# Bringing the memory tokens of a two-block network in through short DRAM runs and VectorE 32x32 transposes instead of TensorE transposes

## The chip, the cores and the metric

One core of one Trainium2 chip runs the whole program. The metric is the device time of one execution in microseconds (us). The kernel before has a median of 956.63 us over three runs (956.61 to 956.69). Everything below that is said of a place in the program comes from one profiled execution of it.

## What is computed

Two residual blocks over 256 tokens of width 1024, in float32. The first has a feed-forward, a mixer and a second feed-forward ("f2u" and "f2d" are the kernel's names of its up and down half); the second block has its own mixers, a cross attention over 256 memory tokens, and a feed-forward. The change touches only how the memory tokens get into the chip for the cross attention:

```python
mn = rms_norm_2(mem, norm_mem[l])                       # mem: 256 tokens x 1024
xkv = (mn @ xa_w_kv[l]).reshape(b, mem.shape[1], 2, XA_HEADS, XA_HEAD_DIM)
xk = rms_norm_2(xkv[:, :, 0], xa_k_norm[l])
xv = xkv[:, :, 1]
```

TensorE contracts over partitions, so the product `mn @ xa_w_kv` needs the memory with its 1024 features along the partitions (eight groups of 128) and the 256 tokens along the free axis. In DRAM a token is one row of 1024 numbers.

## The kernel before

**Work and staging.** All weights go through TensorE as a high and a low part: a weight slab (8 chunks of 128x256 for most stages, 11 in the down halves of the feed-forwards) is loaded from DRAM by the SP queue into one of two `raw` buffers, ScalarE rounds it into `wh` (`split_hi`, L464), VectorE takes the rest into `wl` (`split_lo`, L483), and TensorE multiplies three times (high x high, high x low, low x high; `product`, L798). Activations are split in the same way (`ah`/`al`, `hh`/`hl`, `mo`/`mlo` and so on). A slab of 8 chunks is 48 matmuls of 128x256, and a slab of 11 chunks is 66. In PSUM there are two accumulators `acc` (L) and six side banks `part` (Q).

**Order.** Each engine has its own program written out by hand, and semaphores join them. The SP queue issues the loads in slab order; the load of slab s waits until `wl` of slab s-2 is done (L505 and L591), because it overwrites that slab's `raw` buffer. ScalarE's split of slab s waits for its landing and for TensorE's last use of slab s-2. All these loads are on one DMA queue, q1.

**The memory.** After the four loads of the stage "wo" (the last projection of the first block's mixer) the SP queue waits for `m_num` 3 and issues one load of the whole memory, 1 MB, into `memraw` (L619): tokens on partitions, each row of 4 KB one run. Then come the loads of f2u, first the gate slab, then the up slab. Much later, in f2d, the memory is used:

- TensorE, after the second slab of the first output group of f2d, waits for the load and transposes 16 pieces of 128x128 into the banks Q[2] to Q[5] (`memory_in`, L1092, whose instructions stand at L936).
- ScalarE squares the two halves of `memraw` for the norm (`memory_hi`, L1746) and later writes `mo`, the high part of the gained memory, out of the banks (L1752).
- VectorE makes `e7` from the sums of squares (`memory_lo`, L2519) and later `mlo`, the low part (L2525).

**Around the start of f2u.** VectorE runs, in this order: `split_lo` of the third slab of wo and later of the fourth, the addition of each wo result into `xT` (L2199), the low halves `al` of the next input (L2048), `split_lo` of the first f2u slab, and so on. ScalarE interleaves `split_hi` (L464), the high halves `ah` (L1466) and squares for the norm n3 (L1468). ScalarE then takes the square root (`std`, L1492), and VectorE the reciprocal (L2070) and the first scaled result `sil` (L2111), which frees the accumulator for the third f2u slab.

The memory's space: `memraw` lies behind the f2u hidden tiles, `mo` lies where `sigo` was and `mlo` where the first half of `gate` was; `gate` is last read when `mg` reaches 4, after the fourth slab of the stage "pm".

Of the kernel before, what the change touches and what calls it, by code (L numbers as in the profile page):

```python
# [18 lines left out]
P = 128  # L19
# [50 lines left out]
def shared_signals():  # L70

    kinds = [
        ("norm", ("hi", "lo"), (4, 4), [(f"n{k}", 1) for k in (1, 2, 3, 5, 6, 8)]),
        ("norm", ("sq", "ps", "ss"), (4, 3, 1), [(f"n{k}", 1) for k in (2, 3, 5, 6, 8)]),
        ("norm", ("sd", "rs"), (1, 1), [(f"n{k}", 1) for k in (1, 2, 3, 5, 8)]),
        ("norm", ("rc", "sp"), (1, 1), [(f"n{k}", 1) for k in (1, 2, 5)]),
        ("norm", ("hs",), (1,), [(f"n{k}", 1) for k in (3, 8)]),
        ("softmax", ("mx", "ex", "sc", "tp", "pt", "pv", "yo"), (4, 4, 1, 1, 1, 1, 1), [("at", 8), ("ml", 4), ("xa", 2)]),
        ("ff", ("hh", "hl", "si", "sr"), (1, 1, 1, 1), [("f1u", FP), ("f2u", FP), ("f3u", FP)]),
    ]  # L80
    found = {}
    for kind, signals, each, stages in kinds:
        for sig, n in zip(signals, each):
            base = 0
            for st, units in stages:
                found[f"{st}_{sig}"] = (f"{kind}_{sig}", base)
                base += n * units

    chains = {
        "mixer2_dve": [("e7", 1), ("mem_lo", 4), ("kpe", 1), ("la_lo", 1), ("rho2", 1), ("kv_e", 1), ("kv_rd", 1), ("akv", 1),  # L90
                       ("rho7", 1), ("k_ss", 4), ("k_ms", 1), ("eq", 1), ("kt", 1), ("qt", 1), ("gl_cum", 2),
                       ("gl_d", 1), ("q_ss", 4), ("q_ms", 1), ("gl_am", 2), ("gl_S", 3), ("gl_ss", 2), ("gl_ms", 1),
                       ("gl_y", 2), ("e6", 1), ("xq_y", 2), ("xf_ms", 1)],
        "mixer2_act": [("mem_sq", 2), ("mem_hi", 4), ("la_sq", 1), ("mem_sd", 1), ("kpe_sq", 1), ("kv_sd", 1), ("lq_sq", 1),
                       ("k_sq", 4), ("gl_zr", 1), ("q_sq", 4), ("k_sd", 1), ("gl_l", 3), ("q_sd", 1), ("gl_e", 3), ("gl_ketok", 1),
                       ("sog", 1), ("gl_sq", 2), ("gl_sd", 1), ("xf_sd", 1)],
        "mixer2_pe": [("mem_ps", 4), ("kv_ps", 1), ("uk_ps", 3), ("gl_z", 1), ("uq_ps", 3), ("kq_T", 8),
                      ("gl_keT", 1), ("gl_att", 1), ("gl_dS", 3), ("gl_o", 2), ("go_T", 2), ("xq_ss", 2)],
    }
    for sem, order in chains.items():  # L100
        base = 0
        for sig, n in order:
            found[sig] = (sem, base)
            base += n
    return found
# [28 lines left out]
def build(nc, A, consts, out):  # L134
# [5 lines left out]
    with ctx:  # L140
        def sb(name, shape, dt=f32, scope=ctx):
            return scope.enter_context(nc.sbuf_tensor(name, shape, dt))
# [10 lines left out]
        def signal(name, count):  # L153

            return S(name), SHARED.get(name, (name, 0))[1] + count
# [113 lines left out]
                cl = sb("cl", [P, DC, T], f32r, scope=s2)  # L269

        mo = sb("mo", [P, DC, T], f32r)
        mlo = sb("mlo", [P, DC, T], f32r)

        with ExitStack() as sc:
            hh = sb("hh", [P, FC, T], f32r, scope=sc)
            hl = sb("hl", [P, FC, T], f32r, scope=sc)
            sil = sb("sil", [P, 512], scope=sc)
            hid = sb("hid", [P, 512], scope=sc)
            with ExitStack() as s2:
                gpad = sb("gpad", [P, 2, T + 2], scope=s2)  # L280
                gcv = sb("gcv", [P, 512], scope=s2)
                vraw = sb("vraw", [P, 2, P], scope=s2)
            with ExitStack() as s2:
                memraw = sb("memraw", [P, TB, D], scope=s2)

        with ExitStack() as sc:
            with ExitStack() as s1:
# [202 lines left out]
        def _(sp):  # L490
# [125 lines left out]
            many("pm", A["w_proj_mlstm"][0].rearrange("(k p) c -> p k c", p=P), 0)  # L616
            many("wo", A["w_out"][0].rearrange("(k p) c -> p k c", p=P), 0)
            sp.wait_ge(*signal("m_num", 3))
            sp.dma_start(memraw[:, :, :], A["mem_2"][0].rearrange("(b p) c -> p b c", p=P)).then_inc(S("mem_in"), 16)  # L619
            feed_forward("f2u", "f2d", A["ffn2_w_gate"][0], A["ffn2_w_up"][0], A["ffn2_w_down"][0])  # L620
            s0 = SLAB0["w2"]
            load(s0, 0, win2[:, :, J_CKV:J_CKV + 160], "pe")
# [26 lines left out]
        def _(pe):  # L649
# [439 lines left out]
            by_pairs("pm", "mo", bh, bl)  # L1089
            by_pairs("wo", "mg", ch, cl)  # L1090

            def memory_in(q, r):  # L1092
                if (q, r) == (0, 1):
                    pe.wait_ge(*signal("mem_in", 16))
                    transpose_in(memraw, "mem_ps", Q[2:6])

            feed_forward("f2u", "f2d", "n3", between=memory_in)


            def key_sums():  # L1100
# [358 lines left out]
        def _(act):  # L1459
# [279 lines left out]
            def memory_hi(q):  # L1739

                if q == 0:
                    act.wait_ge(*signal("mem_in", 16))
                    for b in range(TB):
                        if b:
                            act.wait_ge(*signal("mem_sq", b))
                        A_(stmp[:, :, :].rearrange("p a t -> p (a t)"), memraw[:, b, :], ACT.Square, scale=1.0 / 32,  # L1746
                           accum_out=ms7[:, b:b + 1]).then_inc(S("mem_sq"), 1)
                elif q < 3:
                    for j in (2 * q - 2, 2 * q - 1):
# [284 lines left out]
        def _(dve):  # L2034
# [480 lines left out]
            def memory_lo(q):  # L2515

                if q == 0:
                    dve.wait_ge(*signal("mem_sq", 2))
                    V.tensor_scalar(e7[:, :], ms7[:, 0:2], EPS, EPS, ADD, MUL).then_inc(S("e7"), 1)  # L2519
                elif q < 3:  # L2520
                    for j in (2 * q - 2, 2 * q - 1):
                        dve.wait_ge(*signal("mem_hi", j + 1))
# [517 lines left out]
```

## Time and profile before

| | |
|---|---|
| median of 3 runs | 956.63 us (956.61 to 956.69) |
| the profiled execution's own time | 956.85 us |
| its span, first to last instruction | 955.1 us |
| granted TensorE clock, mean | 1.000 |
| DMA on queue q1, share of 16 engines' span | 56.2% |

The span is the time between the first and the last instruction, so 1.75 us of the execution's own time lie around it. The profile's DMA share counts the time of packets on 16 DMA engines; since packets overlap on an engine, a short window can show over 100%. TensorE's matmuls are pipelined: one of 128x256 is shown with 0.28 us but a new one starts every 0.113 us, so its rate is read from starts.

### The profile page before, as it was taken

To read this page: it belongs to the slowest core of one execution; us is meant where nothing else is said; L and a number is where in the kernel's file an instruction comes from. 1 tells how busy PE (TensorE), PEld (TensorE's weight loads), DVE (VectorE), ACT (ScalarE), POOL (GpSimd) and SP (SyncE) were. 2 spreads that over 40 slices of the span, in tenths; PEclk is the share of its full clock that TensorE was granted. 3 is DMA by queue.
4 is the path that set the end of the run, shared out by engine and by line. 5 is a ranking of instruction groups with operands and counts; after the bars stand their busy time and mean duration, and the time that the engine had idled before them with its cause. 6 is when DMAs were issued, how large, how long until landed. Compare 5 with 4: busy or idle time off the path is not lost.

```text
span 955.1 us, 20476 instructions
## 1 busy us (share of the span) xinstructions
PE 950.9 (100%) x8278; PEld 937.9 (98%) x8278; DVE 695.5 (73%) x1090; ACT 537.5 (56%) x783; POOL 128.8 (13%) x87
## 2 busy tenths in 40 slices
PE   9999999999999999999999999999999999999998
PEld 9999999999999999999999999999999999999998
DVE  5767666477879968878676666588698898887752
ACT  6554454355558964456544464587676674555541
POOL 0111111010026100002111112310002021222100
DMA  8775575555454453575566665355245355655861
GB/s 266 233 229 178 184 249 184 178 167 181 150 193 152 134 175 118 192 261 180 181 206 189 222 211 182 95 166 177 90 149 168 126 177 178 214 181 178 259 203 66
DMA packets 169168, 172.42 MB, mean 181 GB/s; under 512 B 5749, under 2 KB 167055, under 8 KB 168975
## 3 DMA queue, kind: packets, MB, share of 16 engines
q1 hardware_dynamic: 168270, 170.70, 56.2%
q8 instruction: 48, 0.79, 0.4%
q10 hardware_dynamic: 832, 0.79, 0.3%
q14 instruction: 18, 0.14, 0.0%
HBM read 170.42 MB, written 1.06 MB: 180 GB/s over the span
## 4 chain that ended last, share of the span: by engine, by line
PE 99%; DMA 0%; DVE 0%; ACT 0%; SPq 0%; issue 0%
PE acc L798 88%; PE part L848 1%; PE acc L848 1%; PE part L890 1%; PE part L914 1%; PE acc L671 1%; PE part L1204 1%; PE part L900 1%; PE part L936 0%; DMA xraw<-in_x 0%; PE part L1194 0%; PE part L1227 0%; PE part L1013 0%; PE part L1413 0%; PE part L1214 0%; PE part L1081 0%
## 5 line engine op out<-in xcount | busy, mean ns | idle before, releaser
L464 ACT ACTIVATE wh<-raw 128x1024 fp32r<-128x1024 f32 (+2 forms) x291 | 316.2, 1112 | 269.0 <-PE acc L798 114.0
L483 DVE TENSOR_TENSOR wl<-raw,wh 128x1024 fp32r<-128x1024 f32 (+2 forms) x292 | 389.9, 1374 | 48.2 <-ACT wh L464 47.6
L798 PE MATMUL acc<-ah,wh 128*128 128x256 f32 x1504 | 415.2, 279 | 0.0
L798 PE MATMUL acc<-al,wh 128*128 128x256 f32 x1504 | 409.3, 277 | 0.0
L798 PE MATMUL acc<-ah,wl 128*128 128x256 f32 x1496 | 406.3, 277 | 0.0
L798 PEld LDWEIGHTS acc<-ah,wh 128*128 128x128 f32 x1504 | 282.1, 188 | 3.3 <-issue 2.5
L798 PEld LDWEIGHTS acc<-al,wh 128*128 128x128 f32 x1504 | 280.4, 188 | 0.0
L798 PEld LDWEIGHTS acc<-ah,wl 128*128 128x128 f32 x1496 | 278.1, 188 | 0.1
L2966 POOL TENSOR_TENSOR sil<-sil,rstd 128x512 f32<-128x512 f32 x32 | 57.9, 1809 | 302.5 <-ACT sil L1537 211.1
L798 PE MATMUL acc<-hh,wh 128*128 128x256 f32 x352 | 97.3, 277 | 0.0
L798 PE MATMUL acc<-hh,wl 128*128 128x256 f32 x352 | 97.2, 276 | 0.0
L798 PE MATMUL acc<-hl,wh 128*128 128x256 f32 x352 | 97.2, 276 | 0.0
L2947 POOL TENSOR_TENSOR sq<-sq 128x512 f32<-128x512 f32 x15 | 28.8, 1919 | 312.4 <-ACT sq L1468 256.2
L798 PEld LDWEIGHTS acc<-hh,wh 128*128 128x128 f32 x352 | 66.1, 188 | 0.0
L798 PEld LDWEIGHTS acc<-hl,wh 128*128 128x128 f32 x352 | 66.1, 188 | 0.0
L798 PEld LDWEIGHTS acc<-hh,wl 128*128 128x128 f32 x352 | 66.1, 188 | 0.0
L2142 DVE TENSOR_TENSOR hid<-acc,sil 128x512 f32<-128x512 f32 x33 | 22.8, 691 | 43.4 <-PE acc L798 26.4
L2111 DVE TENSOR_TENSOR sil<-acc,rstd 128x512 f32<-128x512 f32 x22 | 15.2, 691 | 30.3 <-PE acc L798 30.2
L798 PE MATMUL acc<-wh,ah 128*128 128x256 f32 x128 | 36.7, 286 | 0.1
L798 PE MATMUL acc<-wh,hh 128*128 128x256 f32 x132 | 36.4, 276 | 0.0
L798 PE MATMUL acc<-wh,hl 128*128 128x256 f32 x132 | 36.4, 276 | 0.0
L798 PE MATMUL acc<-wl,hh 128*128 128x256 f32 x132 | 36.4, 276 | 0.0
(476 smaller groups left out, 1555.8 us busy)
## 6 DMA issues: line engine op xcount, KB each, us to landing
raw<-in_ffn_w_down SPq DMA_DIRECT2D x24, 1408.0 KB, 6.4
raw<-in_w_in SPq DMA_DIRECT2D x33, 1024.0 KB, 5.3
raw<-in_ffn_w_gate SPq DMA_DIRECT2D x32, 1024.0 KB, 5.3
raw<-in_ffn_w_up SPq DMA_DIRECT2D x32, 1024.0 KB, 5.3
raw<-in_w_out SPq DMA_DIRECT2D x8, 1024.0 KB, 5.1
raw<-in_w_proj_attn SPq DMA_DIRECT2D x4, 1024.0 KB, 5.4
raw<-in_w_proj_mlstm SPq DMA_DIRECT2D x4, 1024.0 KB, 5.7
raw<-in_xa_w_kv SPq DMA_DIRECT2D x4, 1024.0 KB, 5.1
```

The lines of the kernel that those rows point to most:

```text
L464: nc.scalar.activation(wh[:, slot, a * nw:b * nw], raw[:, slot, a * nw:b * nw], ACT.Copy).then_inc(S("w_hi"), 1)
L483: nc.vector.tensor_tensor(wl[:, slot, a * nw:b * nw], raw[:, slot, a * nw:b * nw], f(wh[:, slot, a * nw:b * nw]), SUB).then_inc(S("w_lo"), 1)
L671: ins = mm(o[:, m * T:(m + 1) * T], *three[q], start=first and k + m + q == 0, stop=last and k == 7 and m == 1 and q == which[-1], skip_gr ...
L798: ins = mm(dst, a, b, start=st and q == 0, stop=en_ and q == sweep[-1], skip_group_check=True)
L848: ins = mm(banks[m][:, 0:T], a, b, start=r + k + q == 0, stop=r == 1 and k == 10 and q == 2, skip_group_check=True)
L890: ins = mm(Q[hh_ % 2][:, (hh_ // 2) * 256:(hh_ // 2) * 256 + w], q, k, start=True, stop=True, skip_group_check=True)
L900: ins = nc.tensor.transpose(Q[2 + b][:, hh_ * P:(hh_ + 1) * P], prob[:, u % 2, hh_, b * P:(b + 1) * P], ident)
L914: ins = mm(bank[lo:hi, o0:o0 + P * len(hs)], v, x, start=b == 0 and o0 == 0, stop=b == units[u] - 1, skip_group_check=True)
L2111: V.tensor_tensor(gdst, two_t(L[n % 2][:, :]), factor, MUL).then_inc(free_sem(n), 1)
L2142: V.tensor_tensor(hid[:, :], L[(n + 1) % 2][:, :], sil[:, :], MUL).then_inc(free_sem(n + 1), 1)
L2947: G.tensor_tensor(sq[:, 0, :], sq[:, 0, :], sq[:, j, :], ADD).then_inc(S(st + "_ps"), 1)
L2966: G.tensor_tensor(two_t(sil[:, :]), two_t(sil[:, :]), factor, MUL).then_inc(S(up + "_sr"), 1)
```

## The change

The memory is loaded twice. `memrow` is what `memraw` was (tokens on partitions, 4 KB runs), but lies where `mlo` will be, and serves only ScalarE's squares. Its load now waits for `mg` 4 as well. `mem32` is new: four loads, one for each j of 0 to 3, fill partitions 32j to 32j+31. Partition 32j+c holds, for each of the 8 chunks k and 8 token groups a, the 32 features 128k+32j to 128k+32j+31 of token 32a+c. Each of these is a run of 128 bytes in DRAM; there are 32 x 8 x 8 = 2,048 in a load and 8,192 in the four. VectorE then transposes 32x32 blocks, straight into the banks Q[2] to Q[5], with four instructions of 128x512. The 16 TensorE transposes go.

```diff
--- before.py
+++ after.py
@@ -94,7 +94,7 @@
         "mixer2_act": [("mem_sq", 2), ("mem_hi", 4), ("la_sq", 1), ("mem_sd", 1), ("kpe_sq", 1), ("kv_sd", 1), ("lq_sq", 1),
                        ("k_sq", 4), ("gl_zr", 1), ("q_sq", 4), ("k_sd", 1), ("gl_l", 3), ("q_sd", 1), ("gl_e", 3), ("gl_ketok", 1),
                        ("sog", 1), ("gl_sq", 2), ("gl_sd", 1), ("xf_sd", 1)],
-        "mixer2_pe": [("mem_ps", 4), ("kv_ps", 1), ("uk_ps", 3), ("gl_z", 1), ("uq_ps", 3), ("kq_T", 8),
+        "mixer2_pe": [("kv_ps", 1), ("uk_ps", 3), ("gl_z", 1), ("uq_ps", 3), ("kq_T", 8),
                       ("gl_keT", 1), ("gl_att", 1), ("gl_dS", 3), ("gl_o", 2), ("go_T", 2), ("xq_ss", 2)],
     }
     for sem, order in chains.items():
@@ -269,6 +269,8 @@
                 cl = sb("cl", [P, DC, T], f32r, scope=s2)
 
         mo = sb("mo", [P, DC, T], f32r)
+        with ExitStack() as sc:
+            memrow = sb("memrow", [P, TB, D], scope=sc)
         mlo = sb("mlo", [P, DC, T], f32r)
 
         with ExitStack() as sc:
@@ -281,7 +283,7 @@
                 gcv = sb("gcv", [P, 512], scope=s2)
                 vraw = sb("vraw", [P, 2, P], scope=s2)
             with ExitStack() as s2:
-                memraw = sb("memraw", [P, TB, D], scope=s2)
+                mem32 = sb("mem32", [P, DC, 8, 32], scope=s2)
 
         with ExitStack() as sc:
             with ExitStack() as s1:
@@ -616,7 +618,11 @@
             many("pm", A["w_proj_mlstm"][0].rearrange("(k p) c -> p k c", p=P), 0)
             many("wo", A["w_out"][0].rearrange("(k p) c -> p k c", p=P), 0)
             sp.wait_ge(*signal("m_num", 3))
-            sp.dma_start(memraw[:, :, :], A["mem_2"][0].rearrange("(b p) c -> p b c", p=P)).then_inc(S("mem_in"), 16)
+            sp.wait_ge(*signal("mg", 4))
+            sp.dma_start(memrow[:, :, :], A["mem_2"][0].rearrange("(b p) c -> p b c", p=P)).then_inc(S("mem_in"), 16)
+            squares32 = A["mem_2"][0].rearrange("(a c) (k j r) -> j c k a r", c=32, j=4, r=32)
+            for j in range(4):
+                sp.dma_start(mem32[32 * j:32 * j + 32, :, :, :], squares32[j]).then_inc(S("mem_sq32"), 16)
             feed_forward("f2u", "f2d", A["ffn2_w_gate"][0], A["ffn2_w_up"][0], A["ffn2_w_down"][0])
             s0 = SLAB0["w2"]
             load(s0, 0, win2[:, :, J_CKV:J_CKV + 160], "pe")
@@ -1089,12 +1095,7 @@
             by_pairs("pm", "mo", bh, bl)
             by_pairs("wo", "mg", ch, cl)
 
-            def memory_in(q, r):
-                if (q, r) == (0, 1):
-                    pe.wait_ge(*signal("mem_in", 16))
-                    transpose_in(memraw, "mem_ps", Q[2:6])
-
-            feed_forward("f2u", "f2d", "n3", between=memory_in)
+            feed_forward("f2u", "f2d", "n3")
 
 
             def key_sums():
@@ -1743,7 +1744,7 @@
                     for b in range(TB):
                         if b:
                             act.wait_ge(*signal("mem_sq", b))
-                        A_(stmp[:, :, :].rearrange("p a t -> p (a t)"), memraw[:, b, :], ACT.Square, scale=1.0 / 32,
+                        A_(stmp[:, :, :].rearrange("p a t -> p (a t)"), memrow[:, b, :], ACT.Square, scale=1.0 / 32,
                            accum_out=ms7[:, b:b + 1]).then_inc(S("mem_sq"), 1)
                 elif q < 3:
                     for j in (2 * q - 2, 2 * q - 1):
@@ -2517,6 +2518,9 @@
                 if q == 0:
                     dve.wait_ge(*signal("mem_sq", 2))
                     V.tensor_scalar(e7[:, :], ms7[:, 0:2], EPS, EPS, ADD, MUL).then_inc(S("e7"), 1)
+                    dve.wait_ge(*signal("mem_sq32", 64))
+                    for j in range(4):
+                        V.transpose(Q[2 + j][:, :], mem32[:, 2 * j:2 * j + 2, :, :].rearrange("p k a r -> p (k a r)")).then_inc(S("mem_ps"), 1)
                 elif q < 3:
                     for j in (2 * q - 2, 2 * q - 1):
                         dve.wait_ge(*signal("mem_hi", j + 1))
```

Two places show what moves. The first is the SP queue behind the last loads of wo (`ISA` rows are waits or loop housekeeping). Before:

```order
L515 ISA
L515 DMA raw<-in_w_out 128x8x256
L525 REGISTER_ALU
L525 COMPARE_AND_BRANCH
L619 DMA memraw<-in_mem 128x2x1024
L587 UNCONDITIONAL_BRANCH
L587 ISA
L591 ISA
```

With the change:

```order
L517 ISA
L517 DMA raw<-in_w_out 128x8x256
L527 REGISTER_ALU
L527 COMPARE_AND_BRANCH
L622 DMA memrow<-in_mem 128x2x1024
L625 DMA mem<-in_mem 32x64x32 x4
L589 UNCONDITIONAL_BRANCH
L589 ISA
L593 ISA
```

Four more DMA issues stand between the memory's load and the first gate slab of f2u, on the same queue. The second place is VectorE in f2d, behind the first addition into `xT` (L2166 before, L2167 after) and the small `e7` instruction. Before:

```order
L483 TENSOR_TENSOR wl<-raw,wh 128x1536
L483 TENSOR_TENSOR wl<-raw,wh 128x1280
L2166 SCALAR_TENSOR_TENSOR xT<-acc,xT 128x512
L2519 TENSOR_SCALAR e<-ms 128x2
L483 TENSOR_TENSOR wl<-raw,wh 128x1536
L483 TENSOR_TENSOR wl<-raw,wh 128x1280
```

With the change:

```order
L485 TENSOR_TENSOR wl<-raw,wh 128x1536
L485 TENSOR_TENSOR wl<-raw,wh 128x1280
L2167 SCALAR_TENSOR_TENSOR xT<-acc,xT 128x512
L2520 TENSOR_SCALAR e<-ms 128x2
L2523 STREAM_TRANSPOSE part<-mem 128x512 x4
L485 TENSOR_TENSOR wl<-raw,wh 128x1536
L485 TENSOR_TENSOR wl<-raw,wh 128x1280
```

The four transposes have come between `e7` and the next slab's `split_lo`.

## Rows read from the trace of the kernel before

**Rows 1.** the page: busy time of each engine

```profile
PE 950.9 (100%) x8278; PEld 937.9 (98%) x8278; DVE 695.5 (73%) x1090; ACT 537.5 (56%) x783; POOL 128.8 (13%) x87
```

**Rows 2.** the page: the chain that ended last, by engine and line

```profile
PE acc L798 88%; PE part L848 1%; PE acc L848 1%; PE part L890 1%; PE part L914 1%; PE acc L671 1%; PE part L1204 1%; PE part L900 1%; PE part L936 0%; DMA xraw<-in_x 0%; PE part L1194 0%; PE part L1227 0%; PE part L1013 0%; PE part L1413 0
```

**Rows 3.** waits of PE, whole span (total us, times, longest us)

```profile
PE part L922 <- DVE stmp L2237: 1.1, 1, 1.1
PE part L936 <- DMA xraw<-in_x: 0.2, 1, 0.2
```

**Rows 4.** timeline of PE, 567 to 570.5 us (start, us, engine, line)

```profile
567.87 0.28 PE L798 MATMUL acc<-hh,wl 128*128 128x256 f32 x1
567.98 1.91 PE L936 MATMUL part<-cst,memraw 128*128 128x128 f32 x16
569.65 0.36 PE L798 MATMUL acc<-hh,wh 128*128 128x256 f32 x1
569.85 0.28 PE L798 MATMUL acc<-hl,wh 128*128 128x256 f32 x1
```

**Rows 5.** timeline of the SP queue, 380 to 480 us

```profile
417.14 0.41 SPq L619 DMA_DIRECT2D memraw<-in_mem  x1
419.90 0.37 SPq L591 DMA_DIRECT2D raw<-in_ffn_w_gate  x1
```

**Rows 6.** DMA issues, 419.5 to 420.5 us (KB, us to landing)

```profile
raw<-in_ffn_w_gate SPq DMA_DIRECT2D x1, 1024.0 KB, 8.5
```

**Rows 7.** timeline of ACT, 428 to 441 us

```profile
428.42 2.02 ACT L464 ACTIVATE wh<-raw 128x1024 fp32r<-128x1024 f32 x2 [3.25 <-DMA raw<-in_ffn_w_gate]
...
433.45 0.91 ACT L1466 ACTIVATE ah<-xT,vec 128x256 fp32r<-128x256 f32 x2 [1.70 <-DVE xT L2199]
```

**Rows 8.** timeline of DVE, 429 to 444 us

```profile
429.52 2.36 DVE L483 TENSOR_TENSOR wl<-raw,wh 128x1024 fp32r<-128x1024 f32 x2 [0.75 <-ACT wh L464]
...
441.40 1.74 DVE L2070 RECIPROCAL rstd<-std 128x256 f32<-128x256 f32 x1
443.17 0.69 DVE L2111 TENSOR_TENSOR sil<-acc,rstd 128x512 f32<-128x512 f32 x1
```

**Rows 9.** timeline of PE, 432.2 to 432.9 us

```profile
432.53 0.28 PE L798 MATMUL acc<-ah,wh 128*128 128x256 f32 x1
```

**Rows 10.** DMA packets, 421.2 to 424.2 us

```profile
DMA packets 482, 1.18 MB, mean 394 GB/s; under 512 B 17, under 2 KB 256, under 8 KB 481
```

**Rows 11.** DMA packets, 210 to 211 us

```profile
DMA packets 1130, 0.14 MB, mean 141 GB/s; under 512 B 1056, under 2 KB 1130, under 8 KB 1130
```

**Rows 12.** DMA packets, 210.4 to 210.6 us

```profile
DMA packets 391, 0.02 MB, mean 123 GB/s; under 512 B 391, under 2 KB 391, under 8 KB 391
```

**Rows 13.** DMA packets, 48.5 to 49 us

```profile
DMA packets 417, 0.06 MB, mean 127 GB/s; under 512 B 387, under 2 KB 417, under 8 KB 417
```

**Rows 14.** DMA packets, 49.2 to 49.4 us

```profile
DMA packets 130, 0.02 MB, mean 79 GB/s; under 512 B 123, under 2 KB 130, under 8 KB 130
```

**Rows 15.** timeline of PE, 7 to 9.5 us

```profile
7.62 0.41 PE L671 MATMUL acc<-ah,wh 128*128 128x256 f32 x1
7.83 0.41 PE L671 MATMUL acc<-ah,wl 128*128 128x256 f32 x1
...
8.68 0.28 PE L671 MATMUL acc<-ah,wl 128*128 128x256 f32 x1
```

**Rows 16.** line 936: TensorE transposes (ns min/median/max, first and last start us)

```profile
L936 PE MATMUL part<-cst,xraw x16: 270/345/473, 4.8 to 10.8; 128*128 128x128 f32 x16
```

**Rows 17.** timeline of DVE, 548 to 606 us

```profile
568.18 0.69 DVE L2166 SCALAR_TENSOR_TENSOR xT<-acc,xT 128x512 f32<-128x512 f32 x1 [4.50 <-PE acc L798]
568.79 0.16 DVE L2519 TENSOR_SCALAR e<-ms 128x2 f32<-128x2 f32 x1
568.86 3.15 DVE L483 TENSOR_TENSOR wl<-raw,wh 128x1536 fp32r<-128x1536 f32 x2
```

## Prediction

> **What bounds the kernel.** I read the page's busy times first, then the chain, then TensorE's waits. PE is busy for 950.9 of 955.1 us [rows 1], the chain that ended last is PE throughout, 88% of the span in the products of one line [rows 2], and in the whole span PE waited 1.3 us for anybody, all of it before the first product [rows 3]. So TensorE sets the time from start to end: what it no longer does is gained in full, and a wait it newly gets is lost in full. The other engines and the DMA count only through the margin by which they are ahead, and the change moves work to two of them.
>
> **Term 1, the transposes that go: -1.75 us.** The 16 transposes start at 567.98; the next matmul starts at 569.65 and the one behind it at 569.85 [rows 4]. Ordinary matmuls there follow each other at 0.113 us (567.87 to 567.98 is one such step), so without the transposes the one at 569.85 would start at 568.10. That is 1.75 us, on PE, and nothing hides it now.
>
> **Term 2, the new loads, which are the change's price.** They stand on the SP queue between the memory load (issued at 417.14) and the first gate slab of f2u (issued at 419.90) [rows 5]. The wait for `mg` 4 costs nothing: VectorE finishes the fourth pm result before it splits the second wo slab, and the SP queue already waits for that split before the last wo load. Five issues at about 0.4 us each take as long as the queue was idle anyway. What matters is that the gate slab's data now queue behind all of it.
>
> How late may the gate slab be? It landed 8.5 us after its issue [rows 6], at 428.4, and ScalarE, which had been waiting for it, started to split it at 428.42 [rows 7]. VectorE started its part at 429.52 and did two halves in 2.36 us [rows 8], so the first half was ready at 430.7, 2.3 us behind the landing. PE took it up at 432.53 [rows 9]. The margin is 432.53 - 430.7 = **1.8 us**. The memory's 1 MB is already in that: the queue was full at 394 GB/s from 421.2 to 424.2 [rows 10], and 1 MB there takes 2.7 us. `memrow` takes that place unchanged.
>
> How long do 8,192 packets of 128 bytes take? No row shows them. If only bytes counted it would be the same 2.7 us [rows 10]; that is the floor. Rows with short packets (64 bytes mostly) are nearer: 1,056 under 512 B in the microsecond from 210 [rows 11], 391 in 0.2 us at the very best [rows 12], 387 in half a microsecond at 48.5 [rows 13] and 123 in 0.2 us at 49.2 [rows 14], the last while the small tables load. That is 1,056, 1,955, 774 and 615 a microsecond, and 8,192 packets at these rates take 7.8, 4.2, 10.6 and 13.3 us. I take 7.8 us from rows 11, since it is a whole microsecond of one load of the same kind (short runs from many rows of DRAM). The gate slab then lands at 436.2, PE can start at 438.5, and it loses 7.8 - 1.8 = **6.0 us**.
>
> The Trainium skill, "DMA: Bandwidth & Descriptors", § Specifications, says that a transfer needs at least 512 B per descriptor for line rate, and the same page, § Bandwidth, gives a cause: about 3 cycles of overhead per packet on top of one per 32 bytes. By that formula, as an estimate, a 128-byte packet costs 7 cycles where a 1 KB packet costs 35, so the megabyte takes 8 x 7 / 35 = 1.6 times as long as it does in 1 KB runs, some 4.3 us, and the sum below would be +0.7 us in place of +5.5.
>
> **Term 3, what follows the stall: +1.2 us.** Two things, of which the larger counts since one covers the other. (a) The norm's chain. ScalarE's `ah` of the last input pair stood at 433.45 [rows 7], and 10.4 us later, at 443.9, `sil` freed the accumulator for the third slab [rows 8]. PE wants it after two slabs of 48 steps of 0.113 us and the norm's own matmul, 443.4 and a little, so this chain had no margin. Counted from the landing, the last `ah` comes after the slab's split (2.02 us), one pair of `ah`, one VectorE split and one addition, about 4.2 us, where it was 5.0 us before; but the second slab's split then also comes later against PE (ready 7.9 us behind the landing, wanted at 7.7), and `split_lo` of the third slab stands ahead of the reciprocal. I work out 0.7 to 1.1 us. (b) TensorE's clock. In the first products the starts are 0.21 us apart (7.62 to 7.83) and a matmul is shown with 0.41 us, from 8.68 on with the 0.28 us of everywhere else [rows 15]: that is the lower and the upper of TensorE's two levels, 1.2 and 2.4 GHz. (The granted clock reads 1.00 there too, so I go by the durations.) From the first transposes at 4.8 [rows 16] the low level had lasted 3.9 us by then. PE is never idle after that, so the trace does not show whether it falls back after a pause of some 6 us. If it does for as long, half of that, 1.9 us, is lost, and if not nothing. Between 0.7 and 1.9 us I take 1.2 us for both.
>
> The Trainium skill, "TensorE: Matmul & The Clock Gate", § HAM oscillation, has waits for a DMA bring the half clock back; by that rule (b) is paid, and term 3 would be 1.9 us at the most.
>
> **Term 4, VectorE's transposes: 0.** Four of 128x512. The nearest row with these shapes is the addition at 0.69 us [rows 17], so 2.8 us; the dearest row of VectorE is the reciprocal, 1.74 us for 256 columns [rows 8], at whose pace the four would take 13.9 us. They go between `e7` at 568.79 and a split of 3.15 us that began at 568.86 [rows 17]. That split serves the slab which PE begins 66 matmuls, 7.5 us, after 569.65, at 577.1 before and 575.4 now. Its first half was ready at about 570.6, so the margin is 4.8 us, and 2.8 us fit. ScalarE needs the banks at 571.5, and the first is ready at 569.6. At the reciprocal's pace PE would lose 13.9 - 4.8 = 9.1 us. I take the addition's, since both only move and touch each number once, and VectorE had just been idle for 4.5 us in front of that addition [rows 17].
>
> **Sum.** -1.75 + 6.0 + 1.2 + 0 = +5.45 us. Against the profiled execution's own 956.85 us that gives 962.3 us; the runs' median is 0.22 us lower, so I give 962.1 us.
>
> **Rivals.**
> - *Short packets are cheap (14%).* At the best rate of rows 12 the loads take 4.2 us; PE waits 2.4 us, too short for the clock, and gains 1.75: 957.3 us. For it: in rows 12 nothing else was on the queue. Against: that was a tail of 0.2 us, of packets half as long. This is within what counts as no change. The Trainium skill's formula above leads here too.
> - *The loads are hidden (5%).* The gate slab's packets do not queue behind the short ones, or these drain in under 3.5 us. Then only term 1 is left: 954.9 us. The deciding point is the 1.8 us margin; at a drain of 3.6 us the change breaks even. Against: on the one queue the gate slab's landing took 8.5 us with the memory ahead of it [rows 6], which is the queueing at work. It would not be slower than before, and just short of a measurable gain.
> - *Short packets are dearer (22%).* The rates of rows 13 and 14 give 10.6 to 13.3 us: a stall of 8.8 to 11.5 us plus 1.5 of term 3, less 1.75: 965.2 to 967.9 us. For it: four access levels, 128 KB between neighbouring runs of a partition, only 32 partitions in each load. Against: rows 13 and 14 are thin because the queue was being fed with tiny tables.
> - *VectorE's transposes are slow (4%).* From 1.2 us each they outlast the margin; at half the reciprocal's pace (7 us in all) PE loses 2.2 us more, 964.3 us. Against: nothing in that move needs more than a copy does.
> - The rest, 55%, is the forecast, with its own range of 959.5 to 964.5 us.
>
> **Range and chances.** The range of 957.3 to 966.5 us runs from the cheap packets to the middle of the dear ones. A measurement of this kernel can tell 0.2%, 1.9 us, from no change. Slower by more than that is the forecast, the dear packets and the slow transposes, and a part of what lies between: 0.83. Within it, 0.14; faster by more than it, 0.03, since removing the transposes alone gives 1.75 us.
>
> **What would show it.** Right: PE's waits get one row of some 6 us behind `split_lo` at 438, none in f2d; the gate slab's landing goes from 8.5 to about 16 us; a window in 424 to 432 shows about a thousand short packets a microsecond; behind the pause matmul starts are 0.213 us apart for a few microseconds if the clock fell; the transposes on VectorE are 0.7 us each and no row of PE at 568 to 590 us waits. Wrong: a landing under 12 us (cheap packets) or over 18 us (dear ones), a PE wait in f2d, or a wait of the SP queue before `memrow`.

## The result and the profile after

The changed kernel took 961.77 us, median of 6 runs (960.96 to 962.36), beside 956.66 us for the kernel before (6 runs, 956.59 to 957.83): 1.0049 times as long, interval 1.0039 to 1.0059. It is slower by 5.1 us. The prediction said 962.1 us and 957.3 to 966.5.

The profiled execution took 961.82 us with a span of 960.1 us, where before they were 956.85 and 955.1. From the page of the changed kernel, the lines on busy times, clock, packets and chain:

```profile
PE 950.2 (99%) x8262; PEld 937.0 (98%) x8262; DVE 698.9 (73%) x1094; ACT 538.7 (56%) x783; POOL 127.9 (13%) x87
...
PEclk9999999999999999998999999999999999999999
...
DMA packets 177423, 173.47 MB, mean 181 GB/s; under 512 B 14004, under 2 KB 175310, under 8 KB 177230
...
PE 98%; DMA 1%; issue 0%; DVE 0%; ACT 0%; ACTq 0%
```

PE is still busy 950.2 us and the chain is still PE [rows 1, 2]. The chain's DMA share was 0% and is 1%, and the granted clock has one slice below 9. The packets under 512 B went from 5,749 to 14,004, and 8,192 of them are the change's. So there are two things to look for: a wait and a spell of low clock. PE's waits over the whole span (total us, times, longest):

```profile
PE acc L804 <- issue: 4.1, 1, 4.1
PE part L942 <- DMA xraw<-in_x: 1.3, 2, 0.8
```

The second row and two more of 1.1 and 0.4 us belong to the start of the run, as in [rows 3]. The first is the new wait. The profile names no engine for it ("issue"), but its place shows what it was. PE's timeline from 432.4 us (start, us busy, idle before in brackets):

```profile
432.44 0.28 PE L804 MATMUL acc<-ch,wl 128*128 128x256 f32 x1
436.83 0.55 PE L804 MATMUL acc<-ah,wh 128*128 128x256 f32 x1 [4.12 <-issue]
437.18 0.41 PE L804 MATMUL acc<-al,wh 128*128 128x256 f32 x1
```

`cl`/`ch` are the last products of wo, `ah`/`al` the first of f2u, so this is the first gate slab, as predicted. From the last ordinary start at 432.44 to 436.83 is 4.39 us where a step is 0.113: the pause costs **4.28 us**. Behind it a step costs 0.21 us. The window table (stretch, its length, then busy us of PE, PEld, DVE, ACT and POOL, then granted clock, DMA share, GB/s):

```profile
434.00:436.00 2.00, 0.00 (x0) 0.00 (x0) 0.50 (x1) 1.59 (x2) 0.00 (x0) 0.69 1.10 351
...
438.00:440.00 2.00, 2.00 (x12) 2.00 (x11) 2.00 (x4) 1.50 (x4) 1.10 (x1) 0.50 0.36 63
440.00:442.00 2.00, 2.00 (x13) 2.00 (x13) 2.00 (x3) 1.83 (x2) 1.91 (x2) 0.61 1.05 364
```

The clock fell during the pause (0.69 on the mean of 434 to 436 us) and is granted at 0.50, the lower level of 1.2 GHz, until about 441.6 (0.61 on the mean of 440 to 442, and 1.00 behind that). From 436.83 to 441.62 PE made 22 steps in 4.79 us; at 0.113 us each they are 2.49, so the low clock cost **2.3 us**. I then matched the products of the two traces one by one. PE is 4.28 us late at the first product of f2u, 6.6 us where the clock is back, and 6.48 from inside the third slab on, since the kernel before loses 0.2 us there by itself. At the place of the 16 transposes this falls to 4.72, a gain of 1.76. The account is 4.28 + 2.2 - 1.76 = **+4.7 us**, and the span grew by 5.0; the other 0.3 us are steps of under 0.1 us later in the program, which I can't place.

Why was the slab late? ACT's and DVE's timelines at the split, which answer to [rows 7, 8]:

```profile
434.41 1.06 ACT L466 ACTIVATE wh<-raw 128x1024 fp32r<-128x1024 f32 x1 [8.75 <-DMA raw<-in_ffn_w_gate]
```

```profile
435.50 2.36 DVE L485 TENSOR_TENSOR wl<-raw,wh 128x1024 fp32r<-128x1024 f32 x2 [6.71 <-ACT wh L466]
```

The slab was there at 434.4, 6.0 us later than before, and PE started 2.4 us after that, where 2.3 were reckoned for the first half. The SP queue answers to [rows 5]:

```profile
416.59 0.37 SPq L517 DMA_DIRECT2D raw<-in_w_out  x1
417.22 0.38 SPq L622 DMA_DIRECT2D memrow<-in_mem  x1
417.65 10.17 SPq L625 DMA_DIRECT2D mem<-in_mem  x4
428.17 1.10 SPq L593 DMA_DIRECT2D raw<-in_ffn_w_gate  x1
```

```profile
418.43 6.26 SPq L625 DMA_DIRECT2D mem<-in_mem  x1
```

The row of 417.65 says that four issues took 10.17 us, and the last one (the same queue from 418.5 us) that one of them, the second load's, was held for 6.26 us. So the gate slab was issued 8.3 us later than before and landed 6.2 us after its issue. It did not stand behind 8,192 queued packets, as the prediction had it: the SP itself stood, and when the slab was issued at 428.17 only the last third or so was still to come (2,819 packets under 512 B from 428.2 us on). The rate of the short packets once they flowed (DMA packets, 428 to 428.5 us), and their whole course (423 to 430 us; the row "GB/s" is the rate in 40 parts of 0.175 us):

```profile
DMA packets 838, 0.11 MB, mean 214 GB/s; under 512 B 838, under 2 KB 838, under 8 KB 838
```

```profile
GB/s 374 398 285 182 313 212 215 214 200 170 47 20 23 23 48 47 148 199 217 217 218 218 166 89 108 67 193 209 217 219 218 186 147 50 170 186 195 219 218 214
DMA packets 8043, 1.24 MB, mean 176 GB/s; under 512 B 7989, under 2 KB 7993, under 8 KB 8042
```

838 in half a microsecond is 1,676 a microsecond, so 8,192 take 4.9 us at that rate. They needed more: 7,989 of them are spread over the 7 us shown. The flow thins out three times, between each load and the next: to 20 to 48 GB/s from 424.75 to 425.8, which starts where the second load's issue ends (418.43 + 6.26 = 424.69), to about 90 from 427.0 to 427.5, and to 50 at 428.8.

VectorE's transposes, in f2d (answers to [rows 17]):

```profile
575.36 2.50 DVE L2523 STREAM_TRANSPOSE part<-mem 128x512 f32<-128x512 f32 x4
```

Four in 2.50 us of record, 0.69 us each, and no wait of PE in f2d.

### The profile page after: what moved, and what is told of

It reads as the page before. It is cut to its first block, busy times and chain, and to the rows that moved or that the text cites. A ratio compares the mean times of both kernels' runs of the same rounds, so it can differ in the third digit from the quotient of the medians.

```text
span 960.1 us, 20453 instructions
## 1 busy us (share of the span) xinstructions
PE 950.2 (99%) x8262; PEld 937.0 (98%) x8262; DVE 698.9 (73%) x1094; ACT 538.7 (56%) x783; POOL 127.9 (13%) x87
## 2 busy tenths in 40 slices
DMA packets 177423, 173.47 MB, mean 181 GB/s; under 512 B 14004, under 2 KB 175310, under 8 KB 177230
## 4 chain that ended last, share of the span: by engine, by line
PE 98%; DMA 1%; issue 0%; DVE 0%; ACT 0%; ACTq 0%
PE acc L804 87%; PE part L854 1%; PE acc L854 1%; PE part L896 1%; PE part L920 1%; PE part L1205 1%; DMA raw<-in_ffn_w_gate 1%; PE part L906 1%; PE acc L677 0%; PE part L1195 0%; PE part L1228 0%; PE part L1019 0%; PE part L1414 0%; PE part L1215 0%; PE part L1087 0%
```

## The experiments

Two questions: how the 5.1 us divide, and what makes the gate slab late. Between executions the start of the run differs by up to 1.5 us, so I compare landings as distances from the last issue of wo on the SP queue: the start of ScalarE's first split of the slab, minus that issue. Before it is 428.42 - 416.55 = 11.9 us; after it is 434.41 - 416.59 = 17.8 us.

### loads_only: the short loads stay, the transposes are TensorE's again

```diff
-        "mixer2_pe": [("kv_ps", 1), ...
+        "mixer2_pe": [("mem_ps", 4), ("kv_ps", 1), ...
...
-            feed_forward("f2u", "f2d", "n3")
+            feed_forward("f2u", "f2d", "n3", between=memory_in)
...
-                    for j in range(4):
-                        V.transpose(Q[2 + j][:, :], mem32[...]).then_inc(S("mem_ps"), 1)
```

> The 16 TensorE transposes are back (they read the row copy), VectorE's four are gone, and the four short-run loads are still issued, though nothing reads them but a wait in f2d. Theory (the price lies in the loads in front of the first gate slab): the pause of 4.3 us and the low clock behind it (22 steps at 0.213 instead of 0.113 us, 2.2 us) stay and the gain of 1.75 us is gone: 956.65 + 4.3 + 2.2 = 963.2 us, and 963.5 if the 0.2 us that the traces leave over belongs to the loads. Rival (VectorE's transposes or their places in f2d cost something): these go, so the time falls short of that, under 962.5 us.

963.86 us beside 957.01: 1.0067 [1.0052, 1.0083]. (Each experiment stands beside runs of the kernel before that were taken with it; their median moves by a few tenths.) That is 6.85 us over before, where the change is 5.1 over its own, so the TensorE transposes are worth 1.7 us here. The loads are the whole price.

### no_short: VectorE's transposes stay, the short loads go

```diff
-            for j in range(4):
-                sp.dma_start(mem32[32 * j:32 * j + 32, :, :, :], squares32[j]).then_inc(S("mem_sq32"), 16)
...
-                    dve.wait_ge(*signal("mem_sq32", 64))
+                    dve.wait_ge(*signal("mem_in", 16))
-                        V.transpose(Q[2 + j][:, :], mem32[:, 2 * j:2 * j + 2, :, :].rearrange(...))
+                        V.transpose(Q[2 + j][:, :], memrow[:, j // 2, (j % 2) * 512:(j % 2) * 512 + 512])
```

> The change without its four short-run loads: VectorE transposes blocks of the row copy instead, so the memory that the cross attention sees is arranged differently. Theory: only the gain of the removed TensorE transposes is left, 956.65 - 1.75 = 954.9 us, with no pause of PE at the start of f2u and none in f2d. Rival (VectorE's transposes cost something in f2d, or the removed transposes were partly hidden): 955.5 us or more.

954.69 us beside 957.01: 0.9976 [0.9966, 0.9985], 2.3 us faster. The transposes on VectorE cost nothing and give what PE no longer does: product for product, PE gains 1.75 us where the 16 transposes stood, and 0.3 more in steps of under 0.1 us elsewhere. With loads_only the two parts add up: +6.85 - 2.3 = +4.5, beside +5.1 for both.

### busy_pe: TensorE works through the pause

```diff
+            for _ in range(36):
+                nc.tensor.transpose(Q[0][:, 0:P], ident, ident)
             feed_forward("f2u", "f2d", "n3")
```

> The change, with 36 TensorE transposes of 128x128 into an unused bank in front of f2u, about 3.8 us of work at 0.104 us each, which fits into the pause of 4.3 us. Theory (a part of the loss is the clock that fell during the pause): the clock stays at its upper level, the 2.2 us are not lost, and the time is 961.8 - 2.2 = 959.6 us. Rival (the clock is not what costs, the engines behind PE set the pace after the pause anyway, for example the norm's chain): 961.2 to 961.8 us, with the same 4.6 us of slow or waiting time. If the low level returns nevertheless, the rows behind the pause show starts 0.213 us apart.

961.14 us beside 957.01: 1.0050 [1.0031, 1.0070]. PE's timeline at the pause, and a window of it:

```profile
434.00 4.09 PE L1099 MATMUL part<-cst 128*128 128x128 f32 x36
437.85 0.37 PE L804 MATMUL acc<-ah,wh 128*128 128x256 f32 x1
```

```profile
434.00:436.00 2.00, 2.00 (x21) 2.00 (x20) 0.00 (x0) 0.58 (x1) 0.00 (x0) 1.00 1.08 355
```

The clock stayed at 1.00 in all five executions, so the low clock was the pause's doing, and the steps behind the pause are ordinary ones. Yet the median is only 0.6 us under the change's, or 1.0 with each beside its own runs of the kernel before. What took the low clock's place is in PE's timeline behind the pause, and in VectorE's:

```profile
440.56 0.28 PE L804 MATMUL acc<-ah,wl 128*128 128x256 f32 x1
440.95 0.36 PE L804 MATMUL acc<-ah,wh 128*128 128x256 f32 x1
...
442.32 0.28 PE L804 MATMUL acc<-ah,wl 128*128 128x256 f32 x1
442.69 0.39 PE L804 MATMUL acc<-ah,wh 128*128 128x256 f32 x1
```

```profile
439.39 3.25 DVE L2051 SCALAR_TENSOR_TENSOR al<-xT,vec,ah 128x256 fp32r<-128x256 f32 x4
442.56 5.21 DVE L485 TENSOR_TENSOR wl<-raw,wh 128x1024 fp32r<-128x1024 f32 x4
```

At 440.95 and 442.69 PE has stood 0.26 to 0.28 us for the next two parts of `al`, which VectorE can make only behind the late slab's `wl`, and at 444.45 as long for the up slab's `wl`; the step behind each is some 0.1 long. Matched product by product, PE loses 1.0 us behind the pause, where the change lost 2.2. At the low clock PE is too slow to meet most of these gaps: **the two parts of term 3 do cover each other**. So keeping the clock up gave back 1.2 of the 2.2 us that the expectation counted on. The pause was 0.4 us shorter as well, the slab having landed that much earlier, but the profiled execution had lost 1.4 us more in its start (the last issue of wo stands at 418.03, where the change has 416.59). That is why this execution, which is the median one, shows so little in its total.

### spread: one short load behind each of four up slabs

```diff
-            for j in range(4):
+            def square_part(j):
                 sp.dma_start(mem32[32 * j:32 * j + 32, :, :, :], squares32[j]).then_inc(S("mem_sq32"), 16)
-            feed_forward("f2u", "f2d", ...)
+            feed_forward("f2u", "f2d", ...,
+                         between=[lambda j=j: square_part(j - 1) if j else None for j in range(5)])
...
-                with sp.Fori(5 if s0 == 0 else 0, FP) as i:
+                for i in range(len(between)):
+                    for r, w in ((0, g), (1, u)):
+                        load(s0 + r, i, w[:, :, i * 256:(i + 1) * 256])
+                        if r == 1:
+                            between[i]()
+                with sp.Fori(5 if s0 == 0 else len(between), FP) as i:
```

> The change with its four short-run loads moved: not in front of the first gate slab of f2u, but one behind each up slab load of the second to fifth pair, where the DMA engines are idle for about half of each slab's time. Theory: a load of 2,048 runs drains in 1.2 us at the 1,680 packets a microsecond seen in the change's trace, the margin of 1.8 us there covers it, and only the gain is left: 954.9 us. Rival 1 (the queue holds the SP queue up for microseconds behind each such load, as it did for the second to fourth in the change, so later slabs are issued late): each costs PE up to 1 us, 955.5 to 959 us, with pauses at the third to sixth pair. Rival 2 (short packets disturb other traffic): the landings of the slabs behind them go from 5.3 to over 8 us.

**955.18 us** beside 957.01, 11 runs: 0.9986 [0.9975, 0.9996]. It is the one version with the loads that beats both kernels, by 1.8 us against the kernel before. PE's longest wait and the SP queue around the first of the loads:

```profile
PE part L951 <- DMA xraw<-in_x: 1.3, 2, 0.9
```

```profile
419.98 0.38 SPq L517 DMA_DIRECT2D raw<-in_ffn_w_gate  x1
...
439.74 0.74 SPq L630 DMA_DIRECT2D mem<-in_mem  x1
441.60 2.90 SPq L517 DMA_DIRECT2D raw<-in_ffn_w_gate  x1
```

The first slab is issued at 419.98 as before. The next slab's issue behind the short load is held too, 2.90 us, but the slabs have margin there and PE waits for none.

### long_runs: the same bytes and partitions in 4 KB runs

```diff
-                sp.dma_start(mem32[32 * j:32 * j + 32, :, :, :], squares32[j]).then_inc(S("mem_sq32"), 16)
+                sp.dma_start(mem32[32 * j:32 * j + 32, ...].rearrange("p (b c) -> p b c", b=2),
+                             A["mem_2"][0][64 * j:64 * j + 64, :].rearrange("(b p) c -> p b c", p=32)).then_inc(S("mem_sq32"), 16)
```

> The change with the same four loads of 256 KB in the same place, but in runs of 4 KB (64 packets each instead of 2,048); VectorE then transposes plain rows, so the memory that the cross attention sees is arranged differently. Theory (the number of packets is the price, by their drain and by the holding up of the SP queue): the bytes take 2.7 us and no issue is held, the gate slab lands 2.7 us later than before, at 431.1, PE pauses 0.9 us with the clock up, and the time is 954.8 + 0.9 = 955.7 us, up to 956.3 with the norm's chain behind it. Rival (the bytes or the number of loads cost as much as the packets): a landing at 434, a pause of 4 us and 961 us.

959.65 us beside 956.72: 1.0031 [1.0020, 1.0042]. The expectation fell. The queue was not held:

```profile
417.55 2.10 SPq L625 DMA_DIRECT2D mem<-in_mem  x4
419.99 0.40 SPq L593 DMA_DIRECT2D raw<-in_ffn_w_gate  x1
```

but the megabyte flowed at half rate though every run had 4 KB:

```profile
DMA packets 63, 0.20 MB, mean 205 GB/s; under 512 B 13, under 2 KB 13, under 8 KB 63
```

205 GB/s beside the 394 of [rows 10]. The slab landed at 16.6 us, PE paused 3.0 us, and the clock was low for 3.2 us behind that. This is the control for the hold-up: nearly the same rate as the short runs have, with nothing held, makes the slab 4.7 us late (16.6 - 11.9), where the change makes it 5.9. So long runs alone don't save it, and I had two suspects left: the run's length, and the 32 partitions.

### long_wide and short_wide: all 128 partitions in each load

```diff
 long_wide
+                sp.dma_start(mem32[:, 2 * j:2 * j + 2, :, :].rearrange("p k a r -> p (k a r)"),
+                             A["mem_2"][0][P * (j // 2):P * (j // 2) + P, 512 * (j % 2):512 * (j % 2) + 512])...
 short_wide
+                sp.dma_start(mem32[:, 2 * j:2 * j + 2, :, :].rearrange("p k a r -> p (k a) r"),
+                             A["mem_2"][0].rearrange("(b p) (k s r) -> b s p k r", p=P, s=2, r=32)[j // 2, j % 2])...
```

> The change with four loads of the same 256 KB in runs of 2 KB into all 128 partitions; the memory that the cross attention sees is arranged differently. Theory (32 partitions halve the rate): these drain at 380 to 394 GB/s, the gate slab lands 2.7 us later than before, at 431.1, PE pauses 0.9 us, and the norm's chain adds about 1 us as in the kernel with two loads in front: 956.3 to 956.9 us. Rival (the long runs' rate of 200 GB/s came from the mix of loads or their number): a landing at 433 and 959.7 us as before.

> The change with four loads in the same place, again 8,192 runs of 128 bytes, but each load fills all 128 partitions (16 runs each) instead of 32 partitions (64 runs each); the memory that the cross attention sees is arranged differently. The loads of long runs into 32 partitions drained at about 200 GB/s, half the rate of the row copy, and landed the gate slab at 433.1; the change's short runs drained at 218 GB/s and landed it at 434.4. Theory (it is the 32 partitions that halve the rate, not the short runs): the short runs now drain faster than at 218 GB/s, the second load's issue is held for less, the gate slab lands at 432 or earlier, PE pauses under 2 us and the time is under 958 us. Rival (a rate limit of some 1,680 short packets a microsecond): 218 GB/s and a landing at 434.4 again, a pause of 4.3 us and 961.8 us.

long_wide, 2 KB runs: 957.02 us beside 956.97, 1.0004 [0.9989, 1.0019]. short_wide, 128 B runs: 961.54 us, 1.0046 [1.0034, 1.0059], the change's own price. DMA packets of long_wide, 424.5 to 425.5 us, and the SP queue of short_wide:

```profile
DMA packets 185, 0.37 MB, mean 375 GB/s; under 512 B 26, under 2 KB 26, under 8 KB 184
```

```profile
418.86 9.97 SPq L625 DMA_DIRECT2D mem<-in_mem  x4
429.18 0.94 SPq L593 DMA_DIRECT2D raw<-in_ffn_w_gate  x1
```

With 128 partitions long runs go at 375 GB/s; the landing is 14.5 us, the pause 1.0 us. Short ones still flow at 205 to 218 GB/s at the most, thin out between the loads, and hold the SP for 9.97 us. So the two limits are separate: **32 partitions halve the rate of long runs; 128-byte runs have about that rate by themselves, with 128 partitions as with 32**, and only the short runs hold the queue.

### pieces: eight loads of 1,024 runs

```diff
-                sp.dma_start(mem32[32 * j:32 * j + 32, :, :, :], squares32[j]).then_inc(S("mem_sq32"), 16)
+                for h in (0, 16):
+                    sp.dma_start(mem32[32 * j + h:32 * j + h + 16, :, :, :], squares32[j][h:h + 16]).then_inc(S("mem_sq32"), 16)
```

> The change with its four short-run loads cut into eight of 1,024 runs (16 partitions each), the same packets in the same place. In the change the second load's issue took 6.3 us, and the DMA engines had gaps between the loads. Theory (the queue takes a limited number of packets, so that a second load of 2,048 is held until the first has drained): a load of 1,024 is taken as a slab's is, the gaps go, and the gate slab lands after the bare drain of 4.9 us, at 433.3 in place of 434.4; PE pauses 3.2 us; 960.7 us, less if the clock stays up. Rival (the gaps come from each load's own tail and start): twice as many loads, twice the gaps, a landing at 435 to 436 and 962.5 to 963.5 us.

966.25 us beside 956.72, in 4 runs of 963.70 to 970.83: 1.0103 [1.0063, 1.0142]. That is worse than either theory. SP queue, and packets from 425 to 429 us:

```profile
418.38 13.52 SPq L626 DMA_DIRECT2D mem<-in_mem  x8
```

```profile
DMA packets 2854, 0.36 MB, mean 90 GB/s; under 512 B 2854, under 2 KB 2854, under 8 KB 2854
```

Loads of half the size are held as well, 13.5 us for the eight, and at 16 partitions the packets go at 714 a microsecond on the mean of those 4 us. PE paused 7.8 us. Small loads are no cure, and their rate is a second effect that I had not asked for, so this run doesn't tell how the hold-up goes with the size of a load.

### two_first, three_first: how many short loads the first slab bears

```diff
-            for j in range(4):
+            for j in range(2):     # three_first: range(3)
                 square_part(j)
...
+                         between=[lambda j=j: square_part(j + 1) if j else None for j in range(3)])
```

> Two of the four short-run loads stay in front of the first gate slab, the other two come behind the up slabs of the second and third pair. Theory: half the packets drain in 2.5 us, and one of them is held for the other, 0.5 to 1 us; the gate slab lands 3.0 to 3.5 us later than before, PE pauses 1.2 to 1.7 us, the clock does not fall, and the norm's chain gives 0.5 more: 956.5 to 957.1 us. Rival (a price proportional to the packets, clock included): half of the 7.0 us that four cost, 954.7 + 3.5 = 958.2 us.

> Three of the four stay in front, the fourth comes behind the up slab of the second pair. Theory: 3.7 us of drain and two hold-ups of 0.5 us, so a landing 4.5 us later, a pause of 2.7 to 3.0 us. Whether the clock falls after that is what this tells: with the clock up, and 1.2 us behind the pause as in the kernel that kept PE busy, 958.6 us; with the clock down for 4.6 us, 959.6 to 959.9 us and starts 0.213 us apart.

two_first: 957.12 us beside 956.72, 1.0004 [0.9994, 1.0014]. three_first: 959.32, 1.0027 [1.0016, 1.0038]. SP queue of two_first:

```profile
417.81 6.60 SPq L630 DMA_DIRECT2D mem<-in_mem  x2
424.45 2.11 SPq L517 DMA_DIRECT2D raw<-in_ffn_w_gate  x1
```

Two loads already hold the SP for 6.60 us; the slab lands at 14.6 us, and PE pauses 1.05 us. The third and fourth load add 1.85 and 1.4 us to the landing. PE of three_first at its pause:

```profile
435.52 0.36 PE L813 MATMUL acc<-ah,wh 128*128 128x256 f32 x1 [2.72 <-issue]
435.72 0.28 PE L813 MATMUL acc<-al,wh 128*128 128x256 f32 x1
```

The pause is 2.9 us, and the steps behind are at the upper level at once. In long_runs, with 3.0 us, they were not. But this execution is the fastest of three_first's eight (958.77 us), and the only one with a mean granted clock of 1.000: the other seven have 0.998 or 0.996 and take 958.90 to 960.91 us, so there the clock did fall. Of long_runs' eight executions one kept it, of gate_first's ten (a pause of 2.5 us in its trace) seven. The pauses of those that have no trace are not known, but what one trace shows of the clock is not what the next execution of the same kernel does. The price of the fall is smaller than its steps suggest: matched product by product, PE loses 1.0 us behind the pause in this trace, by the same gaps as in busy_pe, and 1.4 us in the trace of long_runs, by 14 slow steps without gaps.

### gate_first: the short loads between the first gate and up slab

```diff
+                         between=[lambda: [square_part(j) for j in range(4)]])    # with "if r == 0"
```

> The change with the first gate slab of f2u issued ahead of the four short-run loads, and its up slab behind them. Theory (the SP queue is held up for about 10 us by the four loads, whatever stands behind is issued late): the gate slab is in time; the up slab is issued at 430 instead of 425.7 and lands at 436 to 437, its first half is ready 2.3 us later, PE wants it at 438, so PE pauses about 0.5 to 1.5 us there with the clock up: 955.5 to 956.5 us. Rival (the whole delay of 6 us only moves to the next slab): a pause of over 3 us and 959 us or more.

959.29 us beside 956.97: 1.0022 [1.0012, 1.0032]. The theory missed. PE's waits:

```profile
PE acc L813 <- DVE wl L485: 2.4, 1, 2.4
...
PE acc L813 <- DVE sil L2121: 0.8, 1, 0.8
```

The loads held the SP for 10.97 us, about as in the change, and the up slab, issued at 431.88, came 2.4 us late. Another 0.8 us followed at the third slab, where PE waited for the norm's `sil`. One slab's margin doesn't hide four of these loads; spread over four slabs they are nearly free.

## Why the prediction was right, step by step

**The bound, the sign, the place: right.** PE sets the time; what it lost came at the first gate slab of f2u, and loads_only and no_short give the two parts apart.

**Term 1, -1.75 us: right.** The traces show it to the hundredth at its place: 1.76 us in the change, 1.75 in no_short. By the medians it is 1.7 us in loads_only (6.85 less 5.1) and 2.3 in no_short.

**Term 4, 0: right**, at 0.69 us each, the addition's duration as taken from [rows 17].

**Term 2, +6.0 us, was 4.3 us, and its mechanism was half right.** Two errors ran against each other. The drain was taken as 7.8 us from [rows 11]. At the rate that the packets reached it is 4.9 us (1,676 a microsecond), near the best 0.2 us of [rows 12], which I had set aside as a tail; with the lulls between the loads it is 1,141 a microsecond (7,989 in 7 us), about what rows 11 had. The Trainium skill, "DMA: Bandwidth & Descriptors", § Bandwidth, by its formula for the overhead of a packet, gave 4.3 us as the estimate, the nearest of all to the 4.9. Long_runs shows that the packet's length need not be the cause: with 32 partitions even 4 KB runs reached only 205 GB/s. The other error is the sentence that five issues at about 0.4 us each take as long as the queue was idle anyway. The four new ones took 10.17 us, the second of them 6.26, and the flow thins between the loads. A drain of 4.9 us with a margin of 1.8 would be a pause of 3.1; measured is 4.3, so **hold-up and gaps are 1.2 us**, and the same 1.2 stands between the landings of the change and of long_runs. That the hold-up makes the gaps is my reading; no run has the one without the other. Short_wide holds the same way, long_runs and long_wide do not: it goes with the many short runs of a load, not with its bytes or partitions.

**Term 3, +1.2 us, was 2.2 us.** I put it between "nothing" and 1.9 us for the clock and 0.7 to 1.1 us for the norm's chain, with the larger counting. The clock was low for 4.7 us behind the pause and cost 2.3; the chain added nothing to that. The Trainium skill, "TensorE: Matmul & The Clock Gate", § HAM oscillation, says that waits for a DMA bring the half clock back, and the granted clock of 0.50 agrees (after the pauses of 1.0 and 1.05 us in long_wide and two_first it did not fall, in any of their twenty executions). The cap of 1.9 us that I drew from the start of the run was too low by a little, since this spell was longer than that one. That the smaller part is covered was shown by busy_pe: with the clock kept up, the gaps at `al` and `wl` cost 1.0 us.

So 6.0 + 1.2 = 7.2 was in truth 4.3 + 2.2 = 6.5. That the total was good to 0.3 us is luck: term 2 was 1.7 us too large and term 3 1.0 too small, and of the 0.7 that is left, small steps elsewhere made up 0.3. Predicted for the landing was "about 16 us"; from its issue it was 6.2, from where the issue had stood before 14.5.

**The rivals.** "Short packets are cheap" was right on the rate, within a fifth, and wrong on the time: its 957.3 us had neither hold-up nor clock. The same holds for the formula cited from the Trainium skill, which gives the packets' time alone. "Hidden" and "dearer" are out for this kernel; what "dearer" describes came in pieces, at 966.25 us.

**Open.** Which limit of the queue holds the SP's issue, and whether it is the number of runs in one load or in all. No run shows why long runs into 32 partitions go at half rate, and short ones into 16 at less than half of that, nor where the 0.3 us of small steps come from.

## What to carry to other kernels

Where one engine is busy from end to end, moving work elsewhere gains just the time that it took of that engine (1.75 us here), and the price is paid at the next transfer without margin: look at what stands behind the new loads on their queue. An issue is not 0.4 us when the load before it consists of thousands of short runs. The 10.2 us for which the SP stood are not lost as such, since packets flow meanwhile: what counts is the landing, which was 5.9 us late, 4.9 for the packets and the rest for the gaps in their flow. The cure was one of place: the same four loads cost 6.9 us in one block and half a microsecond at most when each stands behind a slab with a few microseconds to spare (955.18 us, beside 954.69 without them). Avoiding the pause also avoids what follows it, 1.0 to 2.2 us here: at the low clock in slow steps, at the full clock in gaps where the late engines catch up.

## What I had not expected of the hardware

- A load of 2,048 runs of 128 bytes holds the next issue on its queue: 6.3 us for the second load, 10.2 us for four; loads of the same bytes in runs of 2 or 4 KB take 2.1 to 2.2 us for all four.
- 128-byte runs moved at 1,676 a microsecond, 215 GB/s, over half the rate of long runs (394).
- The number of partitions counts by itself: 205 GB/s into 32 with 4 KB runs, 375 into 128 with 2 KB runs; 90 GB/s into 16 with 128-byte runs.
- After pauses of 3.0 to 7.8 us TensorE's clock stood at the lower level for 3.2 to 5.8 us in the traces; after 1.05 us it was never low. The kernels whose traces show pauses of 2.5 to 3.0 us show both: by the mean clock it fell in seven of three_first's eight executions and in three of gate_first's ten.
- The first products of the run start at either level. In the changed kernel they had the upper one, 0.11 us a step, where [rows 15] had the lower. PE's timeline from 7.3 us:

```profile
7.38 0.28 PE L677 MATMUL acc<-ah,wl 128*128 128x256 f32 x1
7.49 0.28 PE L677 MATMUL acc<-ah,wh 128*128 128x256 f32 x1
```
